# H products first in the head of a stage, and another order of steps in three cross-attentions

### Which function is being tuned?

```python
def cross_attention_2(h, mem_n, wq, wkv, wo):
    b, s, _ = h.shape
    q = (h @ wq).reshape(b, s, CROSS_HEADS, CROSS_HD)
    kv = (mem_n @ wkv).reshape(b, mem_n.shape[1], 2, CROSS_HEADS, CROSS_HD)
    k, v = kv[:, :, 0], kv[:, :, 1]
    sc = jnp.einsum('bqhd,bkhd->bhqk', q, k) * (CROSS_HD ** -0.5)
    p = jax.nn.softmax(sc.astype(jnp.float32), axis=-1).astype(v.dtype)
    o = jnp.einsum('bhqk,bkhd->bqhd', p, v).reshape(b, s, D_MODEL)
    return o @ wo
...
h = rms_norm_2(x, cross_norms[l, 0])
m = rms_norm_2(mem, cross_norms[l, 2])
x = x + rms_norm_2(cross_attention_2(h, m, cross_wq[l], cross_wkv[l], cross_wo[l]), cross_norms[l, 1])
```

### What does the change do?

In `head`, each part now waits for ScalarE's `H` of its half (before parts 0 and 2), issues for its eight tiles the two products that need only `H` (H x whi, H x wlo), then waits for `L` and issues the eight L x whi. Before, all three products of a tile stood together behind one wait for `L`. The weight units of a part are now waited for at its start, and a unit is given free with the last of its L x whi.

In `cross`, the loop over steps is written out, in another order. Before: q4 q5, score 0, q6 q7, score 1, turn 0, score 2, turn 1, attend 0, score 3, turn 2, attend 1, rows 0 and 1, turn 3, attend 2, rows 2 and 3, attend 3. After: q4 q5, score 0, q6, score 1, q7, turn 0, score 2, turn 1, attend 0, score 3, attend 1, turn 2, rows 0 and 1, attend 2, turn 3, row 2, attend 3, row 3. The places where a piece of side work (preparing the next memory) may come in are nine instead of twelve behind the start of that preparation.

```diff
--- before.py
+++ after.py
@@ -299,25 +299,37 @@
         o.filler(10 ** 6)
         if mem:
             o.put("mem_load", mem)
-        for step in range(2, 8):
-            if step < 4:
-                for n in (2 * step, 2 * step + 1):
-                    o.work("q", s, n)
-                o.put("q_out", s, step)
-            if step == 3 and mem:
-                prepare(mem, key_fillers)
-            if step < 6:
-                o.put("score", s, step - 2)
-            if step > 3:
-                o.side()
-            if 3 <= step < 7:
-                o.put("turn", s, step - 3)
-            if step >= 4:
-                o.put("attend", s, step - 4)
-                o.side()
-            if 5 <= step < 7:
-                for r in range(2):
-                    o.work("out_row", s, 2 * (step - 5) + r)
+        def row(k):
+            o.work("out_row", s, k)
+        for n in (4, 5):
+            o.work("q", s, n)
+        o.put("q_out", s, 2)
+        o.put("score", s, 0)
+        o.work("q", s, 6)
+        o.put("score", s, 1)
+        o.work("q", s, 7)
+        o.put("q_out", s, 3)
+        if mem:
+            prepare(mem, key_fillers)
+        o.put("turn", s, 0)
+        o.put("score", s, 2)
+        o.put("turn", s, 1)
+        o.put("attend", s, 0)
+        o.side()
+        o.put("score", s, 3)
+        o.side()
+        o.put("attend", s, 1)
+        o.side()
+        o.put("turn", s, 2)
+        row(0)
+        row(1)
+        o.put("attend", s, 2)
+        o.side()
+        o.put("turn", s, 3)
+        row(2)
+        o.put("attend", s, 3)
+        o.side()
+        row(3)
         o.put("prow", "f" if s == "c" else ("b", s[1]))
 
     def ffn(p, s, behind, mid=()):
@@ -966,19 +978,23 @@
         if part == 0:
             for j in range(2):
                 bank_for(*stage, j, hold=True)
-        for k in (2 * part, 2 * part + 1):
-            if k % 4 == 0:
-                e.wait_ge(*dve.after("L", s, 1, k // 4))
-            for n in range(4):
-                i = tile(*spec(n, k))
-                h, lo = m.weight(i)
-                o = banks.of(*stage, n // 2)[:, (n % 2) * T:(n % 2 + 1) * T]
-                e.matmul(o, h, hs[k], start=k == 0 and n % 2 == 0, stop=False, skip_group_check=True)
-                e.matmul(o, h, ls[k], start=False, stop=False, skip_group_check=True)
-                mm = e.matmul(o, lo, hs[k], start=False, stop=k == 7, skip_group_check=True)
-                names = [(*stage, n)] * (k == 7) + [("unit", i // UT)] * (i % UT == UT - 1)
-                if names:
-                    mm.then_inc(*pe.done(*names))
+        rows = [(k, n, tile(*spec(n, k))) for k in (2 * part, 2 * part + 1) for n in range(4)]
+        if part % 2 == 0:
+            e.wait_ge(*act.after("h", s, 1, part // 2))
+        for k, n, i in rows:
+            h, lo = m.weight(i)
+            o = banks.of(*stage, n // 2)[:, (n % 2) * T:(n % 2 + 1) * T]
+            e.matmul(o, h, hs[k], start=k == 0 and n % 2 == 0, stop=False, skip_group_check=True)
+            e.matmul(o, lo, hs[k], start=False, stop=False, skip_group_check=True)
+        if part % 2 == 0:
+            e.wait_ge(*dve.after("L", s, 1, part // 2))
+        for k, n, i in rows:
+            h, lo = m.weight(i)
+            o = banks.of(*stage, n // 2)[:, (n % 2) * T:(n % 2 + 1) * T]
+            mm = e.matmul(o, h, ls[k], start=False, stop=k == 7, skip_group_check=True)
+            names = [(*stage, n)] * (k == 7) + [("unit", i // UT)] * (i % UT == UT - 1)
+            if names:
+                mm.then_inc(*pe.done(*names))
         if part == 3:
             for j in range(2):
                 banks.release(*stage, j)
```

### Where does the old version spend its time?

The page is one execution under the profiler, slowest core; times in us unless marked ns, Lnnn a source line. Parts: engine busy times, 40 slices in busy tenths (PEclk is TensorE's granted clock), DMA queues, the critical chain, the costliest instruction groups (busy, mean ns, idle before and its releaser), DMA issues.

```text
span 2159.1 us, 37978 instructions
## 1 busy us (share of the span) xinstructions
PE 2067.3 (96%) x15552; PEld 1928.5 (89%) x15552; DVE 1378.1 (64%) x1892; ACT 1087.8 (50%) x1684; POOL 43.7 (2%) x44
## 2 busy tenths in 40 slices
PE   7998899999999999999999999999999999998998
PEld 7887788899899988989888998899898989887997
DVE  6765676777466658557866555655477477755554
ACT  5634555645454454445555544544453556545443
POOL 0011000000000000000100000000000010000000
PEclk9998999999999999999999999999999999999999
DMA  7421354565655554533554655565544434544553
GB/s 265 160 68 52 101 184 166 175 196 180 192 198 184 186 168 151 182 132 118 178 196 133 203 189 185 185 197 183 190 162 150 152 126 139 185 165 152 181 187 126
DMA packets 97658, 357.29 MB, mean 165 GB/s; under 512 B 10832, under 2 KB 11088, under 8 KB 97360
## 3 DMA queue, kind: packets, MB, share of 16 engines
q1 hardware_dynamic: 97488, 354.87, 49.9%
HBM read 353.78 MB, written 1.05 MB: 164 GB/s over the span
## 4 chain that ended last, share of the span: by engine, by line
PE 82%; DVE 10%; ACT 5%; issue 2%; DMA 1%; SPq 0%; DVEq 0%; ACTq 0%
PE ps L831 15%; PE ps L832 15%; PE ps L833 15%; PE ps L819 7%; PE ps L896 6%; PE ps L898 6%; PE ps L897 6%; DVE wlo L1416 2%; PE ps L976 2%; PE ps L977 2%; PE ps L978 2%; PE ps L863 2%; PE ps L864 2%; PE ps L865 2%; ACT whi L2124 1%
## 5 line engine op out<-in xcount | busy, mean ns | idle before, releaser
L1416 DVE TENSOR_TENSOR wlo<-raw,whi 128x1024 fp32r<-128x1024 f32 x635 | 770.7, 1223 | 522.7 <-ACT whi L2124 522.3
L2124 ACT ACTIVATE whi<-raw 128x1024 fp32r<-128x1024 f32 x635 | 665.1, 1056 | 424.4 <-PE ps L833 186.6
L831 PE MATMUL ps<-H,whi 128*128 128x256 f32 x2608 | 749.6, 287 | 1.8 <-DVE wlo L1416 1.8
L832 PE MATMUL ps<-L,whi 128*128 128x256 f32 x2608 | 741.3, 284 | 0.0
L833 PE MATMUL ps<-H,wlo 128*128 128x256 f32 x2608 | 741.2, 284 | 0.0
L831 PEld LDWEIGHTS ps<-H,whi 128*128 128x128 f32 x2608 | 504.0, 193 | 7.1 <-issue 2.7
L832 PEld LDWEIGHTS ps<-L,whi 128*128 128x128 f32 x2608 | 503.9, 193 | 0.8
L833 PEld LDWEIGHTS ps<-H,wlo 128*128 128x128 f32 x2608 | 503.7, 193 | 0.0
L896 PE MATMUL ps<-whi,HH 128*128 128x512 f32 x440 | 171.2, 389 | 0.0
L897 PE MATMUL ps<-whi,HL 128*128 128x512 f32 x440 | 171.2, 389 | 0.0
L898 PE MATMUL ps<-wlo,HH 128*128 128x512 f32 x440 | 171.2, 389 | 0.0
(11 more groups left out here) (425 smaller groups left out, 3025.0 us busy)
## 6 DMA issues: line engine op xcount, KB each, us to landing
raw<-in_ws SPq DMA_DIRECT2D x635, 512.0 KB, 4.0
prow<-in_rows SPq DMA_DIRECT2D x11, 512.0 KB, 6.6
row<-in_rows SPq DMA_DIRECT2D x9, 512.0 KB, 5.2
mema<-in_memT SPq DMA_DIRECT2D x4, 512.0 KB, 4.7
mema<-in_mem2T SPq DMA_DIRECT2D x4, 512.0 KB, 6.4
memb<-in_mem2T SPq DMA_DIRECT2D x4, 512.0 KB, 5.6
DT<-in_dec SPq DMA_DIRECT2D x2, 768.0 KB, 5.1
X<-in_x SPq DMA_DIRECT2D x1, 1024.0 KB, 9.6
```

The costliest lines, as they stand in the source:

```text
L831: e.matmul(o, h, hs[k], start=first and k == 0, stop=False, skip_group_check=True)
L832: e.matmul(o, h, ls[k], start=False, stop=False, skip_group_check=True)
L1416: e.tensor_tensor(m.wlo[:, n % SPL, :], r, h.bitcast(F32), SUB).then_inc(*c.lo.done(n))
L2124: e.activation(m.whi[:, n % SPL, :], m.raw[:, n % RAW, :], ACT.Copy).then_inc(*c.hi.done(n))
```

### How long did it take before?

| what | value |
|---|---|
| median of 3 runs | 2157.74 us (2157.15 to 2162.66) |
| the profiled execution | 2160.93 us, span 2159.1 us |
| PE busy | 2067.3 us (96%), 15552 matmuls |
| DVE busy | 1378.1 us (64%) |
| ACT busy | 1087.8 us (50%) |
| granted TensorE clock, mean | 0.989 |
| DMA | 357.29 MB, mean 165 GB/s |

### What happened to the run time?

Change in run time: -0.43%.

The changed kernel takes 2150.46 us (median of 7 runs, 2148.65 to 2153.73) against 2157.74 us before (2157.05 to 2166.63). The ratio of the comparison is 0.9957 with a 95% interval of 0.9942 to 0.9973, which is 9.3 us less (5.8 to 12.5); the two medians lie 7.3 us apart. The time lies inside the predicted range. The middle of the interval is a gain of 0.43%, its near end one of 0.27%. The profiled executions have spans of 2159.1 us before and 2148.7 us after. Of these 10.4 us PE's busy time gave 4.2 us (2067.3 to 2063.1 us, with the same 15552 products), so 6.2 us were idle time by the profile; the busy time of a product has a modelled end, and it also grows in the spells of a lower clock that are told at the end. DVE's busy time is the same 1378.1 us.

The account below looks back on a forecast made before the run. The prediction took TensorE, busy 96% of the span, as the bound. Heads -7.0, softmax waits -2.7 and added switches +0.6 us summed to -9.1 us (0.42%), from 2157.7 to about 2149 us, range 2144 to 2155.

Parts of the forecast that it names:

- A head starts earlier by L's duration, 0.7 us, ten times: Stage heads: products needing only H cover L's computation, so ten starts move up by 0.7 us, 7.0 us less.
- The signalling and the wait for H stay: Stage heads: the 0.2 us of signalling and the wait for H itself remain ahead of the first product.
- Little is given back, as no long wait lies behind a head: Behind the heads: no other long wait lies directly there, so little of the gain should be lost; no size given.
- the way to the other side: Idle time only moves to later wlo or H waits, and cross-attentions lose 1 us or more each: 2157 to 2160 us.
- ScalarE and VectorE, which split the weights, run ahead of TensorE: Where the change acts: TensorE, busy 96% of the span, is the bound; the weight-splitting engines are ahead of it.
- The turn's wait for the softmax goes, 0.9 us in each of three: Cross-attentions, second turn: q7's products (2.9 us) moved in between remove the softmax wait, 2.7 us less together.
- Splitting the q columns costs a switch, 0.2 us in each: Cross-attentions: one more switch from scores to wide products, 0.31 us instead of 0.12, three times, 0.6 us back.
- No idle time to remove at the tail: Cross-attention tail: row 3 behind the last sum gives OL more slack, but no idle to remove was seen there.

### Why was the prediction right, and where its steps were off?

The change made the kernel 9.3 us faster (interval 5.8 to 12.5 us), mainly since TensorE no longer stands idle at the start of a stage while VectorE computes L. (H is the rounded part of the activations, copied by ScalarE, and L what the rounding left, computed by VectorE; `whi` and `wlo` are the same two parts of the weights.) Ten heads start 0.79 us earlier each, 7.9 us in sum; 1.5 us of it is given back in the cross-attentions, and their new order gains 4.2 us, which makes the 10.6 us that the traces show. With the new head alone the kernel was 5.4 us faster (3.5 to 7.3), with the new order of the cross-attentions alone 2.4 us (0.6 to 4.3), and with the new order of products in the head but the wait for L kept ahead of them the ratio to the kernel before was 1.0003 (0.9993 to 1.0013). The time forecast was 2149 us, the measured one 2150.46.

- *A head starts earlier by L's duration, 0.7 us, ten times.* Right in mechanism and nearly in size: 0.79 us. L's 0.70 us went, the 0.02 us between H and L, and 0.06 us of signalling, which the prediction had left in place: TensorE now meets the wait for its weights ahead of the last wait, and goes on 0.14 us behind the release, not 0.20 us. With the wait for L kept but the wait for the weights moved ahead of it, the 0.14 us were there too.
- *The signalling and the wait for H stay.* Right but for these 0.06 us: 2.7 us of waits for H, eight times 0.3 us, stand where 10.7 us for L stood. The 0.14 us between the end of H and the start of the product is listed as "issue". The Trainium skill, Perfetto Trace Analysis, section "Summary: the profiler window per engine type", lists the propagation of a semaphore among what is hidden from the profile, for ScalarE as for TensorE; the trace agrees, as a remainder of 0.14 us that no engine's record covers lies behind ScalarE's copy of 0.61 us.
- *Little is given back, as no long wait lies behind a head.* This step failed in the three cross-attentions, where 0.5 us of the 0.79 us was lost again six microseconds later; idle time moved to a later wait for `wlo`, which the prediction had named as the way to the other side, happened there and in no other stage that ran at the full clock. A head that starts earlier reaches its third weight unit (its part 2) before VectorE has finished `wlo`; on ScalarE a table load (1.28 us) and the copies of the values (1.25 us) stand ahead of the `whi` that this `wlo` is made from. The list of waits of the kernel before couldn't show it, as there was no wait yet; the slack could be read: `wlo` was done 0.46 us (1113.98 to 1114.44) before its use, less than the 0.79 us to be gained. A head that first reads `wlo` eight products later took the old time again (25.52 us to the scores instead of 26.03). Net the head was worth 6.4 us in the traces, where 7.0 us were forecast.
- *ScalarE and VectorE, which split the weights, run ahead of TensorE.* Not everywhere: the waits before already held 22.5 us for `wlo`, in eleven spells up to 11.2 us, which the change left as they were (23.1 us).
- *The turn's wait for the softmax goes, 0.9 us in each of three.* Right: the second scores now start at 1134.52 and the turn at 1141.29, 6.8 us later, where it was 4.95 us (1141.62 to 1146.57). VectorE had the softmax weights E ready at 1139.31. The distance in starts from the scores ahead of the turn fell by 1.05 us (2.78 to 1.73), more than the 0.88 us listed. The forecast had these scores 3.7 us of work ahead of the turn at most; from their start it was 3.9 us (1.73 + 0.44 + 1.73).
- *Splitting the q columns costs a switch, 0.2 us in each.* Wrong: from score 0 to the first turn the order before took 9.21 us and the new one 9.20 us. The 0.31 us between the first two wide products behind scores is no added cost. The first of them starts 0.19 us early: the eight products of the scores take 1.54 us ahead of wide products and 1.73 us ahead of turns, and 1.54 + 0.31 is 1.73 + 0.12. The prediction read one side of a boundary.
- *No idle time to remove at the tail.* Wrong. In the second and third cross-attention the row products behind the last sum stood 0.52 and 0.41 us apart instead of 0.23, each just behind the end of a VectorE pass: OL, the low part of the last sum, and a `wlo`. With the twelve row products of row 3 moved behind the sum neither distance is left. The two cost 0.65 us with their restarts, and with 0.10 us at other boundaries they are 0.75 of the 1.80 us gained there.
- *Not seen at all:* with nine places for side work instead of twelve, VectorE's last pass over the next memory slid behind the last sum in the first cross-attention, and TensorE waited 1.1 us for it. From its first scores to the next junction the first cross-attention gained only 0.60 us, the others 1.80 and 1.79. With two places put back that stretch took 1.19 us less (44.23 for 45.42 us), and the wait was gone.

The order of the cross-attentions was thus worth 4.2 us in the traces where 2.1 us were forecast, and the heads 6.4 where 7.0 were. That the forecast of 9.1 us less lies close to the 9.3 us of the timing is in part luck: the traces make it 10.6 us, the missed gains and the missed losses offset each other in part, and the interval reaches from 5.8 to 12.5 us. The two parts timed alone make 7.8 us, less than the traces' 10.6; why is not shown.

### What carries over to other kernels?

When products of split operands wait for the slower part, put those that need only the early part first: here the gain was the duration of the late part and a little signalling (0.79 us), once for each of the ten places where the engine stood still for it. The head that had not waited gained nothing, and the order of products with the wait kept showed no gain. Before counting such a gain, look at the next few units that the engine reads and how long before their use they are ready; a start that moves up by more than such a slack loses the excess again (0.46 us of slack left 0.29 us of the 0.79 us here). Read stalls from the distances between starts and over whole stretches between two markers, since a modelled end can hide gaps of 0.2 to 0.3 us and one side of a boundary can seem to cost what the other side saved; and count where side work may come in when a loop over steps is written out.

### What was unexpected of the hardware?

In the profile of the kernel before, behind an idle time of 2.74 us for `wlo`, the products stood 0.21 us apart instead of 0.12 from 1053.8 to 1057.2 us. The granted clock of that stretch and of its neighbours (kernel before; us, then busy time by engine, then PEclk, DMA):

```profile
1040.00:1053.50 13.50, 9.62 (x77) 9.07 (x75) 11.38 (x14) 6.72 (x8) 2.60 (x2) 1.00 0.35 118
1053.60:1057.20 3.60, 3.60 (x18) 3.60 (x19) 3.60 (x5) 1.41 (x2) 1.36 (x1) 0.53 0.65 201
1057.30:1069.00 11.70, 11.70 (x100) 11.70 (x99) 10.99 (x14) 5.95 (x7) 2.95 (x2) 1.00 0.82 265
```

The middle stretch is at the level of 1.2 GHz, half of 2.4. In the changed kernel's profile the same place has the same idle time (2.75 us) and 1.00 behind it, and a spell at the half clock (0.50 from 1821.9 to 1824.4 us) stands behind another idle time of 2.74 us for `wlo` instead. The Trainium skill, TensorE: Matmul & The Clock Gate, section "What's actually happening", gives these two states alone; the trace agrees, with 0.50 or 1.00 in stretches that lie inside one spell, and 0.53 in the one above, which reaches over an edge. By an estimate from these distances one such spell costs about 1.5 us (17 products x 0.09 us), and the profiles of this kernel and of its variants have them at different places behind idle times, so the spans of two single profiles can't be compared to better than a few microseconds. The stretches above were therefore compared marker by marker, and the totals rest on the timed runs.
